# One written order per engine at the end of a decoder layer, with the gate in column pieces and the tail weights in long rows

**Trace summary.** The page is one execution under the profiler, slowest core; times in us unless marked ns, Lnnn a source line. Parts: engine busy times, 40 slices in busy tenths (PEclk is TensorE's granted clock), DMA queues, the critical chain, the costliest instruction groups (busy, mean ns, idle before and its releaser), DMA issues. The chain is left out here.

```text
span 1200.5 us, 16073 instructions; the slowest of 8 cores (1191.9 to 1200.5 us)
## 1 busy us (share of the span) xinstructions
PE 1112.1 (93%) x6448; PEld 912.1 (76%) x6448; DVE 722.1 (60%) x937; ACT 408.6 (34%) x519; POOL 105.6 (9%) x94
## 2 busy tenths in 40 slices
PE   3688999999999999899999999999887899999986
PEld 1467888888888888688888887667677898898764
DVE  3797766666776664434233444548766953677975
ACT  4333223223332222121020342533531234356665
POOL 0000000000000000000000134333430300200000
PEclk9889999999999999899999999999978979999998
DMA  7003212222322224641231220100125523799980
GB/s 223 17 8 115 87 55 88 89 105 70 106 88 88 88 88 148 220 158 53 70 123 49 83 80 25 54 18 1 36 52 145 152 76 60 257 316 325 313 280 18
DMA packets 70314, 132.83 MB, mean 111 GB/s; under 512 B 29017, under 2 KB 33113, under 8 KB 67554
## 3 DMA queue, kind: packets, MB, share of 16 engines
q1 hardware_dynamic: 67616, 124.14, 32.2%
q10 hardware_dynamic: 2626, 7.67, 2.1%
HBM read 116.59 MB, written 15.20 MB: 110 GB/s over the span
## 5 line engine op out<-in xcount | busy, mean ns | idle before, releaser
L1088 PE MATMUL psum<-b_high,up_high 128*128 128x512 f32 x616 | 243.3, 395 | 24.2 <-DVE b_low L2087 11.4
L1089 PE MATMUL psum<-b_low,up_high 128*128 128x512 f32 x616 | 242.1, 393 | 0.0
L1090 PE MATMUL psum<-b_high,up_low 128*128 128x512 f32 x616 | 241.9, 393 | 0.0
L1088 PEld LDWEIGHTS psum<-b_high,up_high 128*128 128x128 f32 x616 | 117.2, 190 | 50.4 <-issue 22.1
L1088 PE MATMUL psum<-unit_high,down_high 128*128 128x512 f32 x352 | 138.0, 392 | 5.1 <-DVE down_low L2163 5.1
L1089 PE MATMUL psum<-unit_low,down_high 128*128 128x512 f32 x352 | 137.7, 391 | 0.0
L1090 PE MATMUL psum<-unit_high,down_low 128*128 128x512 f32 x352 | 137.6, 391 | 0.0
L1089 PEld LDWEIGHTS psum<-b_low,up_high 128*128 128x128 f32 x616 | 117.4, 191 | 24.7 <-issue 0.2
L1619 ACT ACTIVATE up_high<-up_full 128x1024 fp32r<-128x1024 f32 (+1 forms) x66 | 76.8, 1194 | 174.0 <-DVE up_full L2122 134.5
L1090 PEld LDWEIGHTS psum<-b_high,up_low 128*128 128x128 f32 x616 | 117.2, 190 | 24.5
L2128 DVE TENSOR_TENSOR up_low<-up_full,up_high 128x1024 fp32r<-128x1024 f32 (+1 forms) x66 | 90.4, 1398 | 3.1 <-ACT up_high L1619 1.1
(11 more groups left out here) (312 smaller groups left out, 1776.7 us busy)
## 6 DMA issues: line engine op xcount, KB each, us to landing
slot<-in_ffn_w SPq DMA_DIRECT2D x15, 2048.0 KB, 19.4
up_full<-in_ffn_up SPq DMA_DIRECT2D x44, 512.0 KB, 3.5
unit_full<-hid_scr SPq DMA_DIRECT2D x11, 1024.0 KB, 7.5
hid_scr<-stage SPq DMA_DIRECT2D x10, 1024.0 KB, 3.9
down_full<-in_ffn_w SPq DMA_DIRECT2D x16, 512.0 KB, 4.6
raw<-in_w_in ACTq DMA_DIRECT2D x13, 512.0 KB, 4.1
raw<-in_w_in SPq DMA_DIRECT2D x9, 512.0 KB, 3.6
xs<-in_xT SPq DMA_DIRECT2D x8, 512.0 KB, 14.7
```

The costliest lines, as they stand in the source:

```text
L1088: pe.matmul(acc, weights_high, high, start=first, stop=False)
L1089: pe.matmul(acc, weights_high, low, start=False, stop=False)
L1090: return pe.matmul(acc, weights_low, high, start=False, stop=last)
```

**Timings so far.**

| what | value |
|---|---|
| time, median of 3 runs | 1203.83 us (1201.55 to 1222.07) |
| time of the profiled execution | 1202.3 us |
| its span, slowest of 8 cores (core 4) | 1200.5 us |
| spans of the cores | 1191.9 to 1200.5 us |
| TensorE busy | 1112.1 us (93%) |
| VectorE busy | 722.1 us (60%) |
| ScalarE busy | 408.6 us (34%) |
| moved by DMA, 1000 to 1200.5 us | 46.53 MB, mean 231 GB/s |
| loads of the ring's 2048 KB units, median from issue to landing | 19.4 us |

**Task.**

```python
h = h + jnp.concatenate([y_rwkv, y_sgu], axis=-1) @ w_out[i]                   # 1024 x 1024
h = h + 0.5 * swiglu(rms_norm(h, norm_ffn2[i]), ffn2_w1[i], ffn2_w3[i], ffn2_w2[i])  # 1024 x 2816, 2816 x 1024
gate = jax.nn.sigmoid(rms_norm(h, norm_ple[i]) @ w_ple_gate[i])                # 1024 x 1024
h = h + gate * (p[i] @ w_ple[i])                                               # 256 x 1024
return rms_norm(h, norm_final)
```

**Change tried.**

- From the last group on there is one written list per engine: `PE_END`, `ACT_END` and `DVE_END`. ScalarE splits the second-to-last unit of w2 ahead of the last group's SiLU. VectorE multiplies the last hidden columns (`hidden`, `LAST`) ahead of splitting the last unit of w2, adds the first output half between the two splits of the first gate unit, and adds the second output half ahead of the splits of the second gate unit. ScalarE loads the table of Sqrt ahead of the first square, and splits both gate units ahead of the first add.
- The gate is made in three column pieces (512, 256 and 256) in place of two halves; each has its own sigmoid, multiply, add, gain and square.
- The two embedding products come behind the output products of the gMLP half, one ahead of the turns of y and one behind them; their weights come as two loads, issued later, into other places.
- The host lays the tail's weights out unit by unit, so that each partition's row of a full unit is 16 KB in a row of memory (2 or 4 KB before).

```diff
-             [[], [("ple", 0)], [("y_values",)]],
-             [[], [("ple", 1)], []]]
+             [[], [], [("y_values",)]],
+             [[], [], []]]
...
-                    ("out_sgu", 1, 0), ("out_sgu", 1, 2), *[("y_turn", k) for k in range(4)], ("out_rwkv",)]
+                    ("out_sgu", 1, 0), ("out_sgu", 1, 2), ("ple", 0), *[("y_turn", k) for k in range(4)], ("ple", 1), ("out_rwkv",)]
...
-    for j in range(2, NG):
+    for j in range(2, LAST):
         TAIL += [*splits("w3", j), ("up", j, 0), ("silu", j), ("turn_hid", j - 1), *splits("w2", j - 1),
-                 ("up", j, 1)]
-        if j < LAST:
-            TAIL += [("hidden", j), *splits("w1", j + 1), ("down", j - 1, 0), ("down", j - 1, 1)]
+                 ("up", j, 1), ("hidden", j), *splits("w1", j + 1), ("down", j - 1, 0), ("down", j - 1, 1)]
+    GATES = (slice(0, NB), slice(NB, NB + NB // 2), slice(NB + NB // 2, 2 * NB))
+    PE_END = [("up", LAST, 0), ("turn_hid", LAST - 1), ("up", LAST, 1), ("down_part", LAST - 1, 0, 0), ("turn_hid", LAST),
+              ("down_part", LAST - 1, 0, 2), ("down", LAST, 0), ("down", LAST - 1, 1), ("turn", 0), ("down", LAST, 1),
+              ("gate", 0, 0), ("turn", 1), ("gate", 1, 0), ("gate", 2, 0), ("gate", 0, 1), ("gate", 1, 1), ("gate", 2, 1)]
     gates = [splits("w_ple_gate", n) for n in range(2)]
-    TAIL += [*splits("w2", LAST), ("hidden", LAST), gates[0][0], ("down_part", LAST - 1, 0, 0), ("turn_hid", LAST),
-             ("down_part", LAST - 1, 0, 2), gates[0][1], ("down", LAST, 0), ("add", 0), ("down", LAST - 1, 1), ("turn", 0),
-             gates[1][0], ("down", LAST, 1), ("add", 1), ("gate", 0, 0), ("turn", 1), ("gate", 1, 0), gates[1][1], ("mean", 1),
-             ("gate", 0, 1), ("gate", 1, 1), ("gated", 0), ("gated", 1), ("final",)]
+    ACT_END = [*splits("w3", LAST), *splits("w2", LAST - 1), ("silu", LAST), ("turn_hid", LAST - 1), *splits("w2", LAST),
+               gates[0][0], ("turn_hid", LAST), gates[0][1], *gates[1], ("add", 0), ("turn", 0), ("add", 1), ("mean", 1),
+               ("turn", 1), ("gate_table",), ("gated", 0), ("gated", 1), ("gated", 2), ("final",)]
+    late = splits("w2", LAST - 1)
+    DVE_END = [*splits("w3", LAST), late[0], ("turn_hid", LAST - 1), late[1], ("hidden", LAST), *splits("w2", LAST),
+               ("turn_hid", LAST), gates[0][0], ("add", 0), gates[0][1], ("turn", 0), ("add", 1), gates[1][0], ("mean", 1),
+               ("turn", 1), gates[1][1], ("gated", 0), ("gated", 1), ("gated", 2), ("final",)]
     FREE_BANKS = (2, 3, 4, 5, 6, 7)
-    for step in TAIL:
+    for step in TAIL + PE_END:
...
-        w_ple = nc.alloc_sbuf_tensor_at("w_ple", [P, KP, D], F32, offset=wH_at)
-        ple_own = nc.alloc_sbuf_tensor_at("ple_own", [P, D], F32, offset=sq_at)
+        w_ple = [nc.alloc_sbuf_tensor_at(f"w_ple{n}", [P, KP, NB], F32, offset=at)
+                 for n, at in enumerate(((a_own_at + 31) // 32 * 32, sq_at))]
+        ple_own = [kn[:], e_neg[:].rearrange("p k c -> p (k c)")[:, 0:NB]]
...
-            what, j = UNITS[n]
-            if what == "w_ple_gate":
-                return io[what].rearrange("(k p) c -> p k c", p=P)[:, :, half(j)]
-            if what in ("w1", "w3"):
-                return io["ffn2_" + what][0].rearrange("(k p) c -> p k c", p=P)[:, :, j * NB:j * NB + GROUP_COLS[j]]
-            f = GROUP_COLS[j] // P
-            return io["ffn2_w2"][0].rearrange("(f p) c -> p f c", p=P)[:, j * (NB // P):j * (NB // P) + f, :]
+            at = sum(unit_size(i) for i in range(n))
+            return io["tail"][:, at:at + unit_size(n)]
...
-                bank_done(sp, (("AB", PER_HALF - 1), 0))
-                sp.dma_start(w_ple[:], io["w_ple"].rearrange("(k p) c -> p k c", p=P)).then_inc(ple_ready, 16)
+                bank_done(sp, (("own", ON - 1), 0))
+                sp.wait_ge(m["state"], PER_HALF)
+                for n in range(2):
+                    sp.dma_start(w_ple[n][:], io["w_ple"].rearrange("(k p) c -> p k c", p=P)[:, :, half(n)]).then_inc(ple_ready[n], 16)
...
-                sp.dma_start(unit_shape(n, slots[n % RING]), unit_source(n)).then_inc(unit_ready[n % RING], 16)
+                sp.dma_start(slots[n % RING][:, 0:unit_size(n)], unit_source(n)).then_inc(unit_ready[n % RING], 16)
...
-                if step == ("AB", PER_HALF - 1):
-                    load_ple()
                 if step == ("S", PER_HALF - 1):
                     load_out(0)
                     load_tail(0)
                 if step == ("S", PER_HALF):
+                    load_ple()
                     output_constants()
...
-            def gate(n, part):
-                key = (("gate", n, 0), 0)
-                to = claim(key) if part == 0 else bank_of(key)
+            def gate(i, part):
+                key, n = (("gate", i, 0), 0), (i + 1) // 2
+                at = slice(GATES[i].start - n * NB, GATES[i].stop - n * NB)
+                to = (claim(key) if part == 0 else bank_of(key))[:, 0:at.stop - at.start]
                 high, low = split_views("w_ple_gate", n)
                 part_split(pe, "w_ple_gate", n, part)
                 for k in range(4 * part, 4 * part + 4):
                     pe.wait_ge(t["n_ready"], KD + k + 1)
-                    done = split_products(to, nH[:, k, :], nL[:, k, :], high[:, k, :], low[:, k, :], k == 0, k == KD - 1)
+                    done = split_products(to, nH[:, k, :], nL[:, k, :], high[:, k, at], low[:, k, at], k == 0, k == KD - 1)
...
             def square_half(n):
 
                 act.wait_ge(t["added"], n + 1)
-                bank_read(act, (("up", (LAST, LAST - 1)[n], 1), 0))
-                bank_done(act, (("turn_hid", (LAST, LAST - 1)[n]), 0))
-                act.activation(up_hid[(LAST, LAST - 1)[n] % 2][:], h_own[:, half(n)], ACT.Square,
+                if n == 0:
+                    act.activation(warm[:], rms_eps[:], ACT.Sqrt)
+                    for j in (LAST, LAST - 1):
+                        bank_done(act, (("turn_hid", j), 0))
+                act.activation(up_hid[n][:], h_own[:, half(n)], ACT.Square,
                                accum_out=half_ss[:, n:n + 1]).then_inc(t["half_sum"], 1)
-                if n == 1:
+
+            def gate_table():
+                act.activation(warm[:], rms_eps[:], ACT.Sigmoid)
+
+            def square_gated(i):
+                at = GATES[i]
+                act.wait_ge(t["gated"], 2 * i + 2)
+                act.activation(h_square[:, at], h_own[:, at], ACT.Square,
+                               accum_out=half_ss[:, 2 + i:3 + i]).then_inc(t["half_sum"], 1)
+
+            def gate_sigmoid(i):
+                key, at = (("gate", i, 0), 0), GATES[i]
+                bank_done(act, key)
+                if i == 0:
+                    act.wait_ge(t["rstd"], 2)
+                    for j in (LAST, LAST - 1):
+                        bank_read(act, (("up", j, 1), 0))
+                drain(key, gate_sig[:, at], take(key)[:, 0:at.stop - at.start], ACT.Sigmoid, scale=own_rstd[:, 1:2])
+                if i < 2:
+                    square_gated(i)
+                else:
                     act.activation(warm[:], rms_eps[:], ACT.Sqrt)
 
-            def gate_sigmoid(n):
-                key = (("gate", n, 0), 0)
-                if n == 1:
-                    square_gated(0)
-                bank_done(act, key)
-                if n == 0:
-                    act.wait_ge(t["rstd"], 2)
-                    bank_read(act, (("up", LAST - 1, 1), 0))
-                    bank_read(act, (("up", LAST, 1), 0))
-                drain(key, gate_sig[n][:], func=ACT.Sigmoid, scale=own_rstd[:, 1:2])
-                if n == 1:
-                    act.activation(warm[:], rms_eps[:], ACT.Sqrt)
-
-            def square_gated(n):
-                act.wait_ge(t["gated"], 2 * n + 2)
-                act.activation(up_hid[n][:], h_own[:, half(n)], ACT.Square,
-                               accum_out=half_ss[:, 2 + n:3 + n]).then_inc(t["half_sum"], 1)
-
...
-                    "turn": lambda q: place_high((("turn", q), 0), "ple", q), "gated": gate_sigmoid, "final": final}
-            for step in TAIL:
-                if step == ("add", 1) or step == gates[1][1]:
-                    continue
+                    "turn": lambda q: place_high((("turn", q), 0), "ple", q), "gate_table": gate_table, "gated": gate_sigmoid, "final": final}
+            for step in TAIL + ACT_END:
...
-            def gate_add(n):
-                bank_read(dve, (("gate", n, 0), 0))
+            def gate_add(i):
+                at, n = GATES[i], (i + 1) // 2
+                bank_read(dve, (("gate", i, 0), 0))
                 bank_read(dve, (("ple", n), 0))
-                dve.tensor_tensor(gate_sig[n][:], gate_sig[n][:], ple_own[:, half(n)], ALU.mult).then_inc(t["gated"], 1)
-                dve.wait_ge(t["gated"], 2 * n + 1)
+                ple = ple_own[n][:, at.start - n * NB:at.stop - n * NB]
```

(83 more changed lines are left out.)

**Estimate beforehand.** TensorE was taken to bound the tail up to the last group, with most gains in the last 40 us. The terms 1 + 2.3 + 1 + 1 + 1.5 + 1.7 = 8.5 us led to 1195.5 us, between 1188 and 1204 us.

**Outcome.** Change in run time: -0.34%.

The changed kernel takes 1198.72 us (median of 20 runs, 1196.14 to 1226.9). Its ratio to the kernel before is 0.9966, with a 95% interval of 0.9949 to 0.9982: a gain of 4.1 us of 1203.83, between 2.2 and 6.1 us. The ratio, and not a difference of medians, is the figure to use: the 20 runs of the kernel before have a median of 1223.54 us, because many of them were disturbed on one die, and the ratio leaves such runs out of both kernels.

A forecast was written before the change was run, and what follows sets the result against it.

The forecast's parts named there:

- TensorE bounds the tail up to the last group, and faster loads win little there: Tail before the last group: TensorE busy 19.45 us of 20, about half a microsecond to win there.
- Longer rows are worth at most 1 us, as a term of their own: Tail weight loads: longer rows may make them faster, counted at most 1 us.
- a w2 unit that lands late ahead of ScalarE's next work: Rival at the last SiLU: ScalarE waits for the unit, embedding products add 3 us, 1208 us; no chance of its own.
- TensorE's two waits at the last group, for a low part of a w2 unit and for the last hidden columns: Last group: TensorE waits 2.16 us, then 3.24 us, because VectorE does four splits in a row; both shrink.
- 2.3 us for the hidden product: Last group, VectorE: two half-size splits go behind the hidden product, so TensorE's 3.24 us wait loses 2.3 us.
- 1 us for the earlier ScalarE split: Last group: about 1 us of TensorE's 2.16 us wait goes if ScalarE splits earlier.
- 1 us of clock behind them: After TensorE's two waits: the clock falls to 0.50; with shorter waits perhaps 1 us comes back.
- The add of the second output half behind a split, and the table load behind the square: Last 40 us: a 2.3 us split and a 1.28 us table load leave the path, counted 1.5 us.
- A narrower last piece of the gate saves 1.7 us: End of the kernel: last sigmoid, multiply, add and gain work on 256 columns instead of 512, estimated 1.7 us.
- Moving the embedding products is worth 0: Embedding products: they only move between places where TensorE is busy, 0, within 2 us either way.

**Why the prediction was right in part and wrong in its size.**

The prediction was 1195.5 us, between 1188 and 1204 us, with 0.91 on no change of more than 2%. The time, 1198.72 us, lies in the range. But the forecast was a gain of 8.3 us from 1203.83, and the measured one is 4.1 us (2.2 to 6.1).

**The main cause** of the measured gain is the new order of ScalarE and VectorE from the last group on, together with units that land early enough for it. On all 8 cores it takes 5.2 us off the stretch from the multiply of the second-to-last hidden columns to that of the last ones (17.2 to 12.0 us). Another 2.4 us went off the stretch from there to the add of the second output half (13.9 to 11.5 us); about 0.8 us of it is a low TensorE clock that is gone, and the other 1.7 us are put down to the orders around that add, which no run put back alone. With the hidden product put back behind the two half-size splits, 2.3 us of the first came back; with ScalarE's SiLU put back ahead of the w2 splits, 3.5 us came back. With the orders as changed but the weights in the old short rows, no gain was left in the time (ratio 1.000, 0.9986 to 1.0014), as ScalarE then stood waiting for the gate units on every core, 1.5 to 3.5 us and 1.1 to 2.2 us, ahead of work that TensorE needed. With long rows it waited for none. The long rows alone, in the kernel before, gave 0.9985 (0.9967 to 1.0003) and nothing in the tail. The gain needs both.

Point by point:

- **TensorE bounds the tail up to the last group, and faster loads win little there: right.** TensorE is busy 19.45 us of 20 in both kernels, and the stretch up to the second-to-last hidden columns takes 79.2 us in every kernel measured, at 317 GB/s as at 343 or 350.
- **Longer rows are worth at most 1 us, as a term of their own: the wrong kind of step.** Alone they were worth 0. In the changed kernel they carry 5.3 us of the 6.6 us that the last 47 us gained (45.7 us with short rows, 40.4 us with long ones). The 1.3 us that short rows left, less the 0.9 us that the moved embedding products cost, are too little to show in the time. The prediction had the danger in view, a w2 unit that lands late ahead of ScalarE's next work, and made it a rival. With short rows that wait did come on four of the eight cores, where it cost 0.8 to 1.5 us. The prediction did not see that the layout decides whether it comes true, nor that the gate units, late on all eight cores, cost more.
- **TensorE's two waits at the last group, for a low part of a w2 unit and for the last hidden columns: right in mechanism, too small.** Forecast: 2.3 us for the hidden product and 1 us for the earlier ScalarE split, and 1 us of clock behind them. Measured: 5.2 us up to the last hidden columns. The hidden product was worth 2.3 us when undone, as forecast. The term that was mis-sized is ScalarE's split, forecast at 1 us and worth 3.5 us when undone. In the kernel before, ScalarE sat idle for 6.46 us ahead of the SiLU, and everything on VectorE followed its splits. The clock did come back, for about 0.8 us: in the kernel before, six cores ran 3.4 to 6.4 us of the next stretch at a granted clock of 0.50 and took 13.6 to 14.9 us for it, and the two that ran it at 1.00 took 13.2 us. In the changed kernel all eight ran it at 1.00.
- **The add of the second output half behind a split, and the table load behind the square: borne out in size, 1.5 us forecast.** The stretch to that add lost 1.7 us besides the clock's 0.8 us. That these orders did it was not tested by themselves.
- **A narrower last piece of the gate saves 1.7 us: this step failed.** The stretch after the second add grew by 1.0 us. The forecast counted the last piece's own operations at half width, but not that ScalarE works through the pieces in order, each sigmoid behind the square of the piece before, which waits for two VectorE operations. A third piece adds such a round, 1.8 us from one sigmoid to the next (1186.09 to 1187.91). The narrow last piece itself saved only 0.3 us (1.88 instead of 2.15 us from the last sigmoid to the last square), as ScalarE's table load of 1.28 us then ended later than VectorE's add. With two pieces in the same order the stretch took 15.4 us instead of 16.9 us.
- **Moving the embedding products is worth 0, as they only move between places where TensorE is busy: the reason failed, the size is inside the 2 us allowed.** They had filled a wait for the carried state and part of one for y. Without them TensorE waited 0.8 us and 0.5 us there, where before it waited under 0.2 us for the first and at most 0.2 us for the second. The median of the stretch from the masking of the gMLP position weights to the first tail product, less waits for the issue of instructions, grew from 48.4 to 49.3 us, and was 48.4 us with the products put back.

The sum with measured sizes is 5.2 + 2.4 - 1.0 - 0.9 = 5.7 us, inside the interval of 2.2 to 6.1 us. It falls short of the forecast sum of 8.5 us by 2.8 us: 2.7 us for the gate piece, 0.9 us for the embedding products and 1.0 us for the loads, less 1.8 us that the orders and the clock gave more (7.6 us for a forecast 5.8). That the whole kernel showed 4.1 us and not 5.7 us is within the measurement's uncertainty, and the cause stays open. Ahead of the tail the stretch from the first SwiGLU block's last add to the masking of the gMLP position weights, about 287 us, varies between the cores of one execution, by 7 us in the kernel before and by 10 us in the changed one, and the slowest core sets the time.

The Trainium skill's page "Perfetto Trace Analysis", section "Tensor Engine Instruction (MATMUL, LD_WEIGHTS)", says that ScalarE and VectorE execute strictly in the order issued. The traces agree: in the kernel with the new orders and short rows ScalarE idled 2.48 us for a gate unit, while the copy of the turned last hidden columns, which TensorE had made by then, stood behind that split in its list; TensorE waited 1.8 us for the low part that follows from the copy.

**What to carry to other kernels.**

Before cutting the last piece of a pipeline finer, write down each engine's order and count the rounds between engines: here a third piece cost a round of 1.8 us, because its sigmoid stood behind the square of the piece before. Price a new order together with the transfers it puts at the head of an in-order engine, and don't add "faster loads" as a term of their own: they may be worth nothing alone and most of the gain together. Filler work that covers a wait is free only where it is; before moving it, look for the wait that it hides.

**What the runs showed of the hardware.**

A change of ScalarE's function table took 1.28 us and nothing more. The load began 0.02 us after the sigmoid ahead of it ended (1187.91 + 0.46, 1188.39), and the next function began 0.01 us behind it (1189.68). The Trainium skill's page "ScalarE: Activation LUTs", section "What ACT_TABLE_LOAD costs", has the same 1283 ns for the load, but adds a drain of about 1380 ns for a total of 2.66 us. No such drain shows in this trace, and the measurement decides.

With all 8 cores loading, in the window from 1120 to 1140 us, the changed kernel with rows of 16 KB moved 326 to 353 GB/s per core, 340 in the mean, and the kernel before with rows of 2 and 4 KB moved 312 to 331 GB/s, 322 in the mean. The DMA engines were full either way (shares of 0.97 to 1.01). The Trainium skill's page "DMA: Bandwidth & Descriptors", section "Where 436 GB/s comes from", puts the memory's limit for one core at about 358 GB/s. The mean rates of these windows lie below it, so they agree; one core of the kernel before with long rows moved 363 GB/s in its window, slightly above.
